# Norm seam: mean squares on token partitions by small matmuls, squares tile by tile, projections closed by output tile, x stored where it is kept

## The chip, the cores and the metric

The kernel runs on one core of one Trainium2 chip. The metric is the device time of one execution in microseconds (us), where less is better. The core's engines work side by side, each through its own list of instructions, and wait for each other on semaphores: TensorE (PE in the profile, with its weight loads as PEld), VectorE (DVE), ScalarE (ACT), GpSimd (POOL) and SyncE (SP), whose list here issues the weight transfers. SBUF is the on-chip memory; PSUM, in eight banks, takes what TensorE computes.

## The reference, cut to what matters

Two networks follow each other. The first has two layers, each with a half feed-forward, a mixer (Fourier in the first, retention in the second) and another half feed-forward, on 256 tokens and 256 context tokens. The second has two layers, each with a group of three mixers and a search over 16384 experts, on the 256 tokens. Each part starts with a root mean square norm over the 1024 features of a token:

```
def _rmsnorm(h, g):
    y = h32 * lax.rsqrt(jnp.mean(h32 * h32, axis=-1, keepdims=True) + NORM_EPS)
    return (y * g)

def _modnorm(h, g, shift, scale):
    return _rmsnorm(h, g) * (1.0 + scale) + shift

def _ffn_half(h, g, shift, scale, gate, w_in, w_out):
    a, b = jnp.split(_modnorm(h, g, shift, scale) @ w_in, 2, axis=-1)
    return h + 0.5 * gate * ((jax.nn.silu(a) * b) @ w_out)
...
    for l in range(DEPTH):
        u = rmsnorm(x, ln1_w[l])
        proj = u @ w_in[l]
...
        x = x + merged @ w_out[l]
        x = x + peer_ffn(rmsnorm(x, ln2_w[l]), peer_wq[l], peer_subkeys[l], peer_u[l], peer_v[l])
    return rmsnorm(x, lnf_w)
```

All is in float32. A product of float32 matrices is made here of three matmuls in a rounded format: high part of the weights times high and low part of the input, and low part of the weights times high part of the input.

## The kernel before, in words

x lies in SBUF with features on the 128 partitions: eight feature tiles (d or m, `KD` = 8) of 512 tokens (256 tokens and 256 context tokens, two halves s) or, from the second layer's retention on, of 256 tokens. I call stages of 512 tokens wide and those of 256 narrow. The program is a list of stages written out by hand. Each engine goes through the stages in that order, and what one engine does next to another follows from semaphores alone.

Weights come in blocks of 1 MB (two halves of eight 128x128 tiles), through a ring of four buffers that SyncE fills: block b is requested when block b - 4 is used up (`block_done`). ScalarE rounds each half to the high part (L232, two buffers, so the rounding of a block waits until TensorE is through with the block two places earlier), and GpSimd makes the low part, the remainder, of each half (L260, `leave_rest`). TensorE waits for the remainders (`rest_done`). The three matmuls of a product are L244 to L246.

A `Project` stage multiplies a hidden input by its blocks and adds the result to x. Its loop runs over blocks, over the two input tiles k of a block and over the eight output tiles m, each of which has a PSUM bank for itself; in the last pass (last block, k = 1) each product closes one output tile (`out_done`), and VectorE adds that tile to x (L746, one instruction for 256 tokens) and reports it (`x_ready`).

A `Norm` stage follows. ScalarE squares x, two feature tiles at a time (L503). TensorE sums each squared tile over the features of 32-row groups, with a weight of ones (L534). VectorE copies the sums to SBUF (L553), and one matmul with a full square of ones (L537) puts the sum over all features on every partition, for every token. ScalarE takes the root (L508), for which it may have to load a function table (ACT_TABLE_LOAD), VectorE the reciprocal, into PSUM (L555). VectorE then scales tile after tile (L575, x times gain times reciprocal, into PSUM), ScalarE adds the shift and rounds (L520), and VectorE makes the remainder of the rounded tile (L564). The scaled tiles go through three PSUM banks, two to a bank (`group=2`), and VectorE makes the remainders one group late; ahead of the expert search through four banks, one to a bank. Between squares and root ScalarE rounds the next stage's block 0, and behind the root block 1 (`lead`). Ahead of the expert search VectorE first copies x away in two pieces (L551, `kept_input`), since its place is used for the rounded input; the experts' output is added to that copy.

There are twelve norms and eight projections. Ten norms follow a projection or the experts; one is at the start, and one follows a copy of the whole x between the two networks (L2736).

## Time and profile before

| what | value |
|---|---|
| median of 3 runs | 4942.17 us (4940.61 to 4943.07) |
| the profiled execution's own time | 4941.26 us |
| its span, first to last instruction | 4939.4 us |
| TensorE matmuls busy | 4507.5 us, 91% of the span |
| VectorE, ScalarE, GpSimd busy | 1574.3 us, 1752.6 us, 2803.5 us |
| mean granted TensorE clock | 0.937 of full speed |
| DMA | 648 MB, 131 GB/s over the span |

The span is 1.9 us shorter than the time of the same execution. Shares of busy time are averages over stages of different kinds. The granted clock of TensorE has two levels in this trace, 2.4 GHz (1.00) and 1.2 GHz (0.50).

### The profile page before, as it was taken

How to read it: one execution, taken by the hardware profiler on the slowest of the kernel's cores; microseconds unless marked ns; L12 is line 12 of the kernel's file. 1: busy time of each engine (PE TensorE's matmuls, PEld its weight loads, DVE VectorE, ACT ScalarE, POOL GpSimd, SP SyncE). 2: the span in 40 equal slices, each digit the busy share in tenths (PEclk: the TensorE clock that was granted, in tenths of full speed). 3: DMA queues.
4: the chain of work that ended last, by engine and by line, in shares of the span. 5: the costliest groups of instructions: out<-in, count | busy, mean ns of one | idle time of the engine just before them, and what ended most of it. 6: DMA issues, size and time to landing. Idle time of an engine off the chain costs nothing.

```text
span 4939.4 us, 72697 instructions
## 1 busy us (share of the span) xinstructions
PE 4507.5 (91%) x29978; PEld 4059.0 (82%) x29978; DVE 1574.3 (32%) x3005; ACT 1752.6 (35%) x2705; POOL 2803.5 (57%) x1354
## 2 busy tenths in 40 slices
PE   7998999999989898998867999999998866999999
PEld 5777777778878798977856999999977766999998
DVE  2211221031023232444578111112444678111112
ACT  3223322232143243441233444444441233444444
POOL 3343243344445276740467888887740467888886
PEclk9999999999999998988888999999987888999999
DMA  6624264222223144430130545545430130555544
GB/s 255 246 86 93 98 247 185 94 86 95 93 101 121 60 157 155 170 121 1 52 111 10 187 178 185 181 182 187 170 121 1 52 111 1 186 179 183 182 180 151
DMA packets 94371, 648.49 MB, mean 131 GB/s; under 512 B 9824, under 2 KB 16224, under 8 KB 16608
## 3 DMA queue, kind: packets, MB, share of 16 engines
q1 hardware_dynamic: 87120, 633.21, 34.9%
q10 hardware_dynamic: 7056, 12.49, 1.1%
q8 instruction: 146, 2.39, 0.2%
q14 instruction: 49, 0.40, 0.0%
HBM read 641.46 MB, written 4.19 MB: 131 GB/s over the span
## 4 chain that ended last, share of the span: by engine, by line
PE 83%; DVE 12%; ACT 2%; issue 1%; POOL 1%; DMA 1%; SPq 0%; DVEq 0%; ACTq 0%; POOLq 0%
PE ps L244 23%; PE ps L245 23%; PE ps L246 23%; PE ps L2529 3%; PE ps L399 1%; PE ps L1425 1%; PE ps L1456 1%; POOL ring_rest L260 1%; DVE arena L2091 1%; DVE x L746 1%; PE ps L1778 1%; PE ps L1825 1%; PE ps L988 1%; DMA arena<-in_mod_weights 1%; PE ps L1831 1%
## 5 line engine op out<-in xcount | busy, mean ns | idle before, releaser
L260 POOL TENSOR_TENSOR ring_rest<-ring,rounded 128x1024 fp32r<-128x1024 f32 x1032 | 2508.8, 2454 | 1621.1 <-ACT rounded L232 1353.0
L244 PE MATMUL ps<-part,rounded 128*128 128x256 f32 (+1 forms) x5760 | 1840.7, 320 | 104.5 <-DVE part L564 42.4
L245 PE MATMUL ps<-part,rounded 128*128 128x256 f32 (+1 forms) x5760 | 1828.4, 317 | 0.0
L246 PE MATMUL ps<-part,ring_rest 128*128 128x256 f32 (+1 forms) x5760 | 1826.4, 317 | 0.0
L244 PEld LDWEIGHTS ps<-part,rounded 128*128 128x128 f32 x5760 | 1112.5, 193 | 210.1 <-DVE part L564 40.7
L246 PEld LDWEIGHTS ps<-part,ring_rest 128*128 128x128 f32 x5760 | 1112.3, 193 | 69.2
L245 PEld LDWEIGHTS ps<-part,rounded 128*128 128x128 f32 x5760 | 1113.5, 193 | 66.8
L232 ACT ACTIVATE rounded<-ring 128x1024 fp32r<-128x1024 f32 x528 | 527.5, 1050 | 710.3 <-PE ps L246 702.8
L2651 ACT ACTIVATE rounded<-ring 128x1024 fp32r<-128x1024 f32 x504 | 531.5, 1055 | 378.8 <-DMA ring<-in_weights 371.7
L244 PE MATMUL ps<-x_parts,rounded 128*128 128x256 f32 x2304 | 654.9, 284 | 9.4 <-DVE x_parts L564 8.0
L245 PE MATMUL ps<-x_parts,rounded 128*128 128x256 f32 x2304 | 653.3, 284 | 0.0
L246 PE MATMUL ps<-x_parts,ring_rest 128*128 128x256 f32 x2304 | 653.3, 284 | 0.0
L244 PEld LDWEIGHTS ps<-x_parts,rounded 128*128 128x128 f32 x2304 | 443.8, 193 | 10.6 <-DVE x_parts L564 8.8
L245 PEld LDWEIGHTS ps<-x_parts,rounded 128*128 128x128 f32 x2304 | 443.8, 193 | 0.0
L246 PEld LDWEIGHTS ps<-x_parts,ring_rest 128*128 128x128 f32 x2304 | 443.6, 193 | 0.0
L2681 DVE TENSOR_TENSOR ps<-ps,arena 128x256 f32<-128x256 f32 x256 | 160.1, 625 | 674.1 <-ACT ps L2630 674.1
L2684 DVE TENSOR_TENSOR part<-ps,part 128x256 fp32r<-128x256 f32 x256 | 108.8, 425 | 525.8 <-ACT part L2636 525.8
L665 ACT ACTIVATE arena<-ps 128x512 f32<-128x512 f32 (+1 forms) x88 | 47.9, 544 | 617.8 <-PE ps L246 617.8
L2630 ACT ACTIVATE ps<-ps 128x256 f32<-128x256 f32 x256 | 94.2, 368 | 407.8 <-PE ps L246 407.8
L679 DVE TENSOR_TENSOR part<-ps,arena 128x512 f32<-128x512 f32 (+1 forms) x88 | 55.0, 625 | 565.2 <-ACT arena L665 565.2
L746 DVE SCALAR_TENSOR_TENSOR x<-ps,mods,x 128x256 f32<-128x256 f32 x80 | 31.9, 475 | 513.4 <-PE ps L246 513.4
L2177 POOL TENSOR_TENSOR part<-arena,part 128x1024 fp32r<-128x1024 f32 x6 | 14.4, 2402 | 284.2 <-ACT part L2157 284.2
(326 smaller groups left out, 4225.6 us busy)
## 6 DMA issues: line engine op xcount, KB each, us to landing
ring<-in_weights SPq DMA_DIRECT2D x528, 1024.0 KB, 4.8
arena<-in_mod_weights SPq DMA_DIRECT2D x72, 1024.0 KB, 7.8
arena<-bias_scratch ACTq DMA_DIRECT2D x2, 2048.0 KB, 9.2
bias_scratch<-arena ACTq DMA_DIRECT2D x1, 3072.0 KB, 32.1
x<-in_x SPq DMA_DIRECT2D x1, 2048.0 KB, 9.1
arena<-in_keys ACTq DMA_DIRECT2D x2, 1024.0 KB, 5.0
arena<-in_cst SPq DMA_DIRECT2D x1, 1216.0 KB, 29.7
arena<-in_expo ACTq DMA_DIRECT2D x1, 1024.0 KB, 5.0
```

The lines of the kernel that those rows point to most:

```text
L232: self.nc.scalar.activation(c.rounded[:, s % ROUNDED, half], c.ring[:, slot, half], ACT.Copy)\
L244: mm(out, w[0], a[0], start=start, stop=False)
L245: mm(out, w[0], a[1], start=False, stop=False)
L246: return mm(out, w[1], a[0], start=False, stop=stop)
L260: eng.tensor_tensor(c.ring_rest[:, slot, half], c.ring[:, slot, half], c.rounded[:, (self.s0 + r) % ROUNDED, half].bitcast(F32), ALU.subtr ...
L679: v.tensor_tensor(self.h[:, j, :], self.chip.ps[:, 2 * (j % 2) + 1, 0:self.t], self.silu[:, j % 2, :], ALU.mult)\
L746: last = self.nc.vector.scalar_tensor_tensor(c.x[:, m, cols], c.ps[:, m, cols], gate, c.x[:, m, cols], ALU.mult, ALU.add)
L2529: last = self.nc.tensor.matmul(self.chip.ps[:, n % self.BANKS, i * P:(i + 1) * P], self.hot[:, n % self.BUFS, 0, i], self.hot[:, n % self. ...
L2630: copy(self.hidden(r), c.ps[:, r % 2, 0:N], ACT.Gelu).then_inc(self.gelu_ready.sem, 1)
L2651: self.nc.scalar.activation(c.rounded[:, (self.s0 + r) % ROUNDED, half], c.ring[:, f % RING, half], ACT.Copy)\
L2681: v.tensor_tensor(gelu, gelu, self.gates[:, :, bass.ds(b, 1)].rearrange("p t a -> p (t a)"), ALU.mult)\
L2684: v.tensor_tensor(self.parts[1][:, r % 2, :], gelu, self.parts[0].bitcast(F32)[:, r % 2, :], ALU.subtract)\
```

## The change

In `Norm`: ScalarE first takes the root of a spare one-column value, then rounds the next stage's block 0, both ahead of the squares. Squares go tile by tile, and TensorE waits for each. In place of the one matmul with ones, one matmul for each group of 128 tokens (four in a wide stage, two in a narrow one) uses the sums as its weight and one column of ones as its input, so that the result has tokens on the partitions and one column for each group. Root and reciprocal (into SBUF) run on these four or two columns. A second set of as many matmuls uses a column of the reciprocals, broadcast, as weight and the identity as input, and so puts the reciprocal of every token on all partitions. ScalarE rounds the first half of block 1 between squares and root and the second half behind the root. Each scaled tile has a PSUM bank for itself, three or four in turn, and remainders are two tiles late.

In `Project`: in the last block the loop over output tiles is the outer one, and each output tile gets both its products, one for each k, at once; both remainders of that block are waited for ahead of it. Ahead of the expert search the projection writes x where it is kept, and the two copies are gone. A call at the end of `Project.act` that does nothing, since a norm has no blocks of its own, is taken out.

```diff
-    def round(self, act, j):
+    def round(self, act, j, halves=(0, 1)):
...
-        for h in range(2):
+        for h in halves:
...
-                 lead=None, group=2, slots=(4, 5, 6)):
+                 lead=None, slots=(4, 5, 6)):
         super().__init__(chip)
-        self.group, self.slots = group, slots
+        self.slots = slots
...
-        self.part, self.rt = small
+        self.groups = tokens // P
+        self.part, self.rt, self.inverse = small[0], small[1][:, 0:self.groups], small[1][:, P:P + self.groups]
...
-        self.squared = chip.signals("squared", 4)
+        self.squared = chip.signals("squared", KD)
...
-        n, at = divmod(i, self.group)
-        return self.chip.ps[:, self.slots[n % len(self.slots)], at * N:(at + 1) * N]
-
-    def group_end(self, i):
-
-        return i // self.group * self.group + self.group if self.parts else i + 1
+        return self.chip.ps[:, self.slots[i % len(self.slots)], 0:N]
+
+    def source(self, d, cols):
+        return kept_tile(self.kept, d) if self.kept else self.chip.x[:, d, cols]
...
+        spare = columns(c.vec, "spare")
+        nc.scalar.activation(spare, spare, ACT.Sqrt)
+        if self.next is not None and not self.first_mods:
+            self.next.lead(act, 1)
...
-        for d in range(0, KD, 2):
+        for d in range(KD):
             if early:
-                act.wait_ge(self.before.x_ready.sem, self.before.x_ready.at(d + 2))
-            nc.scalar.activation(self.sq[:, d:d + 2, :], c.x[:, d:d + 2, 0:self.t], ACT.Square)\
-                .then_inc(self.squared.sem, 1)
-        if self.next is not None and not self.first_mods:
-            self.next.lead(act, 1)
+                act.wait_ge(self.before.x_ready.sem, self.before.x_ready.at(d + 1))
+            nc.scalar.activation(self.sq[:, d, :], self.source(d, slice(0, self.t)), ACT.Square).then_inc(self.squared.sem, 1)
+        second = self.next is not None and not self.first_mods and self.next.split > 1
+        if second:
+            self.next.round(act, 1, halves=(0,))
         act.wait_ge(self.mean.sem, self.mean.at(1))
-        nc.scalar.activation(self.rt, c.ps[:, 1, 0:self.t], ACT.Sqrt, bias=columns(c.vec, "eps"), scale=1.0 / (D * self.TILE))\
+        nc.scalar.activation(self.rt, c.ps[:, 1, 0:self.groups], ACT.Sqrt, bias=columns(c.vec, "eps"), scale=1.0 / (D * self.TILE))\
             .then_inc(self.root.sem, 1)
-        if self.next is not None:
+        if second:
+            self.next.round(act, 1, halves=(1,))
+            self.next.led = ROUNDED
+        elif self.next is not None:
...
-                act.wait_ge(self.scaled.sem, self.scaled.at(self.group_end(i)))
+                act.wait_ge(self.scaled.sem, self.scaled.at(i + 1))
...
-            if d % 2 == 0:
-                pe.wait_ge(self.squared.sem, self.squared.at(d // 2 + 1))
+            pe.wait_ge(self.squared.sem, self.squared.at(d + 1))
             rows_ = slice(d % 4 * self.TILE, (d % 4 + 1) * self.TILE)
             last = mm(c.ps[rows_, 0, 0:self.t], c.ones[:, 0:self.TILE], self.sq[:, d, :], start=d < 4, stop=d >= 4)
         last.then_inc(self.summed.sem, 1)
         pe.wait_ge(self.part_kept.sem, self.part_kept.at(1))
-        mm(c.ps[:, 1, 0:self.t], c.ones, self.part, start=True, stop=True).then_inc(self.mean.sem, 1)
+        tokens = [slice(g * P, (g + 1) * P) for g in range(self.groups)]
+        for g in range(self.groups):
+            last = mm(c.ps[:, 1, g:g + 1], self.part[:, tokens[g]], c.ones[:, 0:1], start=True, stop=True)
+        last.then_inc(self.mean.sem, 1)
+        pe.wait_ge(self.inverted.sem, self.inverted.at(1))
+        for g in range(self.groups):
+            last = mm(self.rstd[:, tokens[g]], self.inverse[:, g:g + 1].broadcast_to([P, P]), c.ident, start=True, stop=True)
+        last.then_inc(self.spread.sem, 1)
...
-        for tiles, kept in self.kept or ():
-            nc.vector.tensor_copy(kept, c.x[:, tiles, 0:self.t])
         dve.wait_ge(self.summed.sem, self.summed.at(1))
         nc.vector.tensor_copy(self.part, c.ps[:, 0, 0:self.t]).then_inc(self.part_kept.sem, 1)
         dve.wait_ge(self.root.sem, self.root.at(1))
-        link(nc.vector.reciprocal(self.rstd, self.rt))
+        nc.vector.reciprocal(self.inverse, self.rt).then_inc(self.inverted.sem, 1)
+        dve.wait_ge(self.spread.sem, self.spread.at(1))
...
-            dve.wait_ge(self.rounded.sem, self.rounded.at(self.group_end(i)))
+            dve.wait_ge(self.rounded.sem, self.rounded.at(i + 1))
...
-        lag = (len(self.slots) - 2) * self.group
+        lag = 2
         for i, (d, s) in enumerate(self.tiles):
             cols = slice(s * N, (s + 1) * N)
             gain = self.gain[:, d:d + 1] if self.mod is None else self.mods[:, 3 * self.mod + 1, d, s:s + 1]
-            reused = i - len(self.slots) * self.group
-            if self.parts and reused >= 0:
-                dve.wait_ge(self.input_split.sem, self.input_split.at(self.group_end(reused)))
-            last = nc.vector.scalar_tensor_tensor(self.scaled_tile(i), c.x[:, d, cols], gain, self.rstd[:, cols],
+            if self.parts and i >= len(self.slots):
+                dve.wait_ge(self.input_split.sem, self.input_split.at(i - len(self.slots) + 1))
+            last = nc.vector.scalar_tensor_tensor(self.scaled_tile(i), self.source(d, cols), gain, self.rstd[:, cols],
                                                   ALU.mult, ALU.mult)
             last.then_inc(self.scaled.sem, 1)
...
-            if self.parts and i + 1 == self.group_end(i) and i >= lag:
-                for j in range(i + 1 - self.group - lag, i + 1 - lag):
-                    rest_of(j)
+            if self.parts and i >= lag:
+                rest_of(i - lag)
...
-        for j in range(self.blocks):
-            whi, wlo = self.weights(j)
+        def ready(j, k):
+            pe.wait_ge(c.rest_done[k], self.split_count(j))
+            if self.hidden:
+                pe.wait_ge(self.hidden.h_split.sem, self.hidden.h_split.at(2 * j + k + 1))
+
+        def add(j, k, m, first=False, last=False):
+            w, i = self.weights(j), k * KD + m
+            return self.product(c.ps[:, m, 0:self.t], [x[:, i, :] for x in w], self.inp(2 * j + k), first, last)
+
+        for j in range(self.blocks - 1):
             for k in range(2):
-                pe.wait_ge(c.rest_done[k], self.split_count(j))
-                if self.hidden:
-                    pe.wait_ge(self.hidden.h_split.sem, self.hidden.h_split.at(2 * j + k + 1))
-                first, last = j == 0 and k == 0, j == self.blocks - 1 and k == 1
-
+                ready(j, k)
+                first = j == 0 and k == 0
                 for m in (*range(4, KD), *range(4)) if first else range(KD):
                     if self.hidden and first and m == 0:
                         pe.wait_ge(self.hidden.h_ready.sem, self.hidden.h_ready.at(KF))
-                    i = k * KD + m
-                    out = self.product(c.ps[:, m, 0:self.t], (whi[:, i, :], wlo[:, i, :]), self.inp(2 * j + k), first, last)
-                    if last:
-                        out.then_inc(self.out_done.sem, 1)
-            if last:
-                pe.wait_ge(self.out_done.sem, self.out_done.at(KD))
-                pe.sem_inc(c.block_done, 1)
-            else:
-                out.then_inc(c.block_done, 1)
+                    out = add(j, k, m, first=first)
+            out.then_inc(c.block_done, 1)
+        for k in range(2):
+            ready(self.blocks - 1, k)
+        for m in range(KD):
+            add(self.blocks - 1, 0, m)
+            add(self.blocks - 1, 1, m, last=True).then_inc(self.out_done.sem, 1)
+        pe.wait_ge(self.out_done.sem, self.out_done.at(KD))
+        pe.sem_inc(c.block_done, 1)
...
-                last = self.nc.vector.scalar_tensor_tensor(c.x[:, m, cols], c.ps[:, m, cols], gate, c.x[:, m, cols],
+                to = kept_tile(self.kept, m) if self.kept else c.x[:, m, cols]
+                last = self.nc.vector.scalar_tensor_tensor(to, c.ps[:, m, cols], gate, c.x[:, m, cols],
                                                            ALU.mult, ALU.add)
...
+def kept_tile(kept, d):
+
+    return next(x[:, d - tiles.start, :] for tiles, x in kept if tiles.start <= d < tiles.stop)
...
     return Norm(chip, chip.x[:, :, N:], chip.at(G_SQ, KD, N), small, N, 2, gain=gain, parts=expert_input(chip), kept=kept_input(chip),
-                group=1, slots=(4, 5, 6, 7))
...
-        stages += [merge, Project(chip, tiles_of(merge.parts), KD, N),
+        stages += [merge, Project(chip, tiles_of(merge.parts), KD, N, kept=kept_input(chip)),
```

ScalarE around the norm that opens the second layer (its squares start near 975 us), before:

```order
L232 ACTIVATE rounded<-ring 128x1024 x22
L503 ACTIVATE arena<-x 128x1024 x4
L232 ACTIVATE rounded<-ring 128x1024 x2
L508 ACT_TABLE_LOAD
L508 ACTIVATE arena<-ps,vec 128x512
L232 ACTIVATE rounded<-ring 128x1024 x2
L520 ACTIVATE part_58<-ps,mods 128x256 x16
L665 ACT_TABLE_LOAD
```

and with the change, where L494 is the root of the spare value, L508 the square, L513 the root and L528 the shift:

```order
L232 ACTIVATE rounded<-ring 128x1024 x22
L494 ACT_TABLE_LOAD
L494 ACTIVATE vec<-vec 128x1
L232 ACTIVATE rounded<-ring 128x1024 x2
L508 ACTIVATE arena<-x 128x512 x8
L232 ACTIVATE rounded<-ring 128x1024
L513 ACTIVATE arena<-ps,vec 128x4
L232 ACTIVATE rounded<-ring 128x1024
L528 ACTIVATE part_58<-ps,mods 128x256 x16
```

The two halves of block 0 and the table load have moved ahead of the squares, and one half of block 1 ahead of the root.

VectorE from the projection's stores to the split loop of the expert norm in the second network's first layer (near 2485 us), before:

```order
L746 SCALAR_TENSOR_TENSOR x<-ps,x 128x256 x8
L551 COPY arena<-x 128x1792
L551 COPY mods<-x 128x256
L553 COPY arena<-ps 128x256
L555 RECIPROCAL ps<-arena 128x256
L575 SCALAR_TENSOR_TENSOR ps<-x,vec,ps 128x256 x3
L564 SCALAR_TENSOR_TENSOR x_parts<-ps,x_parts 128x256
L575 SCALAR_TENSOR_TENSOR ps<-x,vec,ps 128x256
L564 SCALAR_TENSOR_TENSOR x_parts<-ps,x_parts 128x256
```

and with the change, where L763 is the store of x, L565 the copy of the sums, L567 the reciprocal, L587 the scaling and L577 the remainder:

```order
L763 SCALAR_TENSOR_TENSOR arena<-ps,x 128x256 x7
L763 SCALAR_TENSOR_TENSOR mods<-ps,x 128x256
L565 COPY arena<-ps 128x256
L567 RECIPROCAL arena<-arena 128x2
L587 SCALAR_TENSOR_TENSOR ps<-arena,vec,ps 128x256 x3
L577 SCALAR_TENSOR_TENSOR x_parts<-ps,x_parts 128x256
L587 SCALAR_TENSOR_TENSOR ps<-arena,vec,ps 128x256
L577 SCALAR_TENSOR_TENSOR x_parts<-ps,x_parts 128x256
L587 SCALAR_TENSOR_TENSOR ps<-arena,vec,ps 128x256
```

The copies of x are gone, the last tile of x goes to `mods` at once, and the reciprocal has two columns.

TensorE from the last product of the projection ahead of that wide norm to the next stage's first matmul, before:

```order
L244 MATMUL ps<-part_61,rounded 128x512
L245 MATMUL ps<-part_62,rounded 128x512
L246 MATMUL ps<-part_61,ring_rest 128x512
L534 MATMUL ps<-arena,cst 32x512 x8
L537 MATMUL ps<-arena,cst 128x512
L244 MATMUL ps<-part_58,rounded 128x512
```

and with the change, where L541 sums the squares:

```order
L244 MATMUL ps<-part_61,rounded 128x512
L245 MATMUL ps<-part_62,rounded 128x512
L246 MATMUL ps<-part_61,ring_rest 128x512
L541 MATMUL ps<-arena,cst 32x512 x8
L546 MATMUL ps<-cst,arena 128x1 x4
L550 MATMUL ps<-cst,arena 128x128 x4
L244 MATMUL ps<-part_58,rounded 128x512
```

The matmul with 512 columns has become four with one column and four with 128.

## Rows read from the trace of the kernel before

**Rows 1.** The page's chain that ended last, shares by engine.

```profile
PE 83%; DVE 12%; ACT 2%; issue 1%; POOL 1%; DMA 1%; SPq 0%; DVEq 0%; ACTq 0%; POOLq 0%
```

**Rows 2.** Time lines of a wide seam: start us, us, engine, line [idle <-releaser].

```profile
446.55 0.39 PE L246 MATMUL ps<-part,ring_rest 128*128 128x512 f32 x1
...
448.69 1.06 ACT L503 ACTIVATE arena<-x 128x1024 f32<-128x1024 f32 x1 [0.51 <-DVE x L746]
...
450.97 0.69 DVE L553 COPY arena<-ps 128x512 f32<-128x512 f32 x1 [2.31 <-PE ps L534]
...
451.72 1.12 PE L537 MATMUL ps<-arena,cst 128*128 128x512 f32 x2 [0.87 <-DVE arena L553]
452.88 0.69 ACT L508 ACTIVATE arena<-ps,vec 128x512 f32<-128x512 f32 x1 [1.83 <-PE ps L537]
453.60 3.36 DVE L555 RECIPROCAL ps<-arena 128x512 f32<-128x512 f32 x1 [1.94 <-ACT arena L508]
457.00 6.36 DVE L575 SCALAR_TENSOR_TENSOR arena<-x,mods,ps 128x256 f32<-128x256 f32 x16
```

**Rows 3.** Time lines of TensorE and VectorE in an expert norm.

```profile
2487.49 1.66 PE L534 MATMUL ps<-arena,cst 128*32 128x256 f32 x16
...
2487.96 2.02 DVE L551 COPY arena<-x 128x1792 f32<-128x1792 f32 x1 [0.16 <-DVEq L750]
2489.89 2.09 DVE L551 COPY mods<-x 128x256 f32<-128x256 f32 x1
2491.91 0.41 DVE L553 COPY arena<-ps 128x256 f32<-128x256 f32 x1
...
2495.41 1.27 DVE L575 SCALAR_TENSOR_TENSOR ps<-x,vec,ps 128x256 f32<-128x256 f32 x3
```

**Rows 4.** Time lines of VectorE and TensorE behind the norm after retention.

```profile
1734.22 1.66 DVE L575 SCALAR_TENSOR_TENSOR ps<-x,mods,ps 128x256 f32<-128x256 f32 x4
...
1736.55 0.58 PE L244 MATMUL ps<-part,rounded 128*128 128x256 f32 x1 [4.67 <-DVE part L564]
...
1740.29 0.58 PE L244 MATMUL ps<-part,rounded 128*128 128x256 f32 x1 [1.31 <-POOL ring_rest L260]
```

**Rows 5.** Time lines of VectorE and TensorE in the norm ahead of retention.

```profile
1377.12 0.87 DVE L575 SCALAR_TENSOR_TENSOR ps<-x,mods,ps 128x256 f32<-128x256 f32 x2
...
1377.26 0.58 PE L244 MATMUL ps<-part,rounded 128*128 128x256 f32 x1 [0.56 <-DVE part L564]
```

**Rows 6.** Time lines, then groups by shape (busy us, mean ns), of small operations.

```profile
131.90 0.95 PE L413 MATMUL ps<-cst,arena 128*128 128x8 f32 x8
...
2510.13 1.05 PE L2329 MATMUL ps<-arena 128*128 128x128 f32 x8
...
L1583 DVE RECIPROCAL arena<-arena x32: 177/178/179, 2178.4 to 3721.0; 128x4 f32<-128x4 f32 x32
...
L1484 ACT ACTIVATE arena<-arena 128x4 f32<-128x4 f32 x8 | 1.6, 202 | 2.1 <-DVE arena L1571 1.8
```

**Rows 7.** Stretches: us, busy PE, PEld, DVE, ACT, POOL, then granted clock.

```profile
1728.50:1736.00 7.50, 2.55 (x18) 0.77 (x18) 4.60 (x8) 6.38 (x10) 5.07 (x3) 0.99 0.38 141
1737.00:1745.00 8.00, 6.69 (x31) 6.33 (x31) 3.90 (x10) 1.68 (x4) 3.23 (x2) 0.50 0.01 2
```

**Rows 8.** Time lines of TensorE and ScalarE in the norm behind the experts.

```profile
3440.62 0.70 PE L537 MATMUL ps<-arena,cst 128*128 128x256 f32 x2 [0.60 <-DVE arena L553]
...
3441.25 1.28 ACT L508 ACT_TABLE_LOAD   x1
3442.55 0.47 ACT L508 ACTIVATE arena<-ps,vec 128x256 f32<-128x256 f32 x1
```

**Rows 9.** Time line of GpSimd at a narrow projection's last block.

```profile
1718.15 4.76 POOL L260 TENSOR_TENSOR ring_rest<-ring,rounded 128x1024 fp32r<-128x1024 f32 x2 [1.00 <-ACT rounded L232]
```

**Rows 10.** Time lines of GpSimd and VectorE in the second network's mixers.

```profile
2067.94 4.78 POOL L260 TENSOR_TENSOR ring_rest<-ring,rounded 128x1024 fp32r<-128x1024 f32 x2 [1.59 <-ACT rounded L232]
...
2070.27 6.55 DVE L1725 RECIPROCAL arena<-arena 128x1024 f32<-128x1024 f32 x1 [21.03 <-ACT arena L1712]
```

19 lines of the change are left out of this document (12 added, 7 removed).

## The prediction

> **What bounds the kernel now.** I read the chain that ended last first: it is 83% TensorE and 12% VectorE [rows 1]. Matrix work is therefore the floor, and this change takes none of it away. The seams, where one stage ends and the next begins, are the places where TensorE stands still and other engines carry the chain, so I read the time lines of the eleven norms on that chain. The twelfth, at the start of the program, waits for modulation weights from memory, and its new steps have slack behind that wait.
>
> A wide seam (512 tokens) is in [rows 2]. The projection's last matmul starts at 446.55 and ends at 446.94. The last Square starts at 448.69, because VectorE, given all output tiles within 5 us, is late with x. The sums are copied at 450.97, the full sum starts at 451.72, the square root at 452.88, the reciprocal at 453.60 and the scaling at 457.00. From the projection's end to the scaling that is 10.06 us, and the reciprocal alone is 3.36 of them. Four norms are like this, with their projections ending near 447, 553, 979 and 1361 us.
>
> In a narrow seam (256 tokens) the same steps are shorter: from the copy of the sums to the scaling 3.50 us [rows 3]. In the two norms ahead of the expert search two copies of x stand on VectorE in front of it [rows 3]: the sums end at 2489.15 (2487.49 + 1.66), but their copy starts only at 2491.91. Behind a narrow seam the next stage starts 2.33 us after the scaling [rows 4], and in three places stalls after a few matmuls for GpSimd's remainder of the second block: 1.31 us in [rows 4], 0.74 and 0.50 in the other two.
>
> **The change, step by step, on a wide seam.** Closing by output tile: the last tile's two halves arrive at the projection's end, so VectorE needs 0.12 us of hop and 0.87 for two updates (the two-instruction row of [rows 5]), and x is whole about 1.0 us after the end. ScalarE's four-element row, 0.20 us, and its 1024-element Square, 1.06 us [rows 2, 6], give 0.63 us for a 512-element Square by a straight line. The Square then ends 1.65 us after the projection, and with the 1.22 us that lie between a Square's end and the copy of the sums today (449.75 to 450.97) the copy starts 2.87 us after it, against 4.03 now: 1.16 saved. From that copy to the scaling today is 6.03 us. New are: the copy 0.69 (unchanged), four one-column matmuls, the root on four columns 0.20, the reciprocal on four columns 0.18 [rows 6], four 128-column matmuls, and six hops that sum to 0.46 (0.04 to 0.12 each in [rows 2]). The matmuls have near twins [rows 6]: four with 8 columns and a full weight load took 0.95 us, four with 128 columns 1.05. That makes 3.53 us, 2.50 saved. Together 3.66 a seam, four times: **14.6 us**.
>
> The matmul prices hold at full clock. In [rows 7] the granted clock is 0.99 over the 7.5 us behind a narrow projection's end, and 0.50 behind that; the new matmuls end 4 us after the projection in a narrow seam and 6.3 in a wide one. I take full clock. At half clock the pair costs 2.0 us more in a wide and 0.95 in a narrow seam, over four wide and six narrow ones 13.7 us: one bound. The other is the same time as now, no cheaper.
>
> **Narrow seams.** Ahead of the copy about 0.5 us goes (x 0.3, at less than half of the 0.7 of a wide seam, where 16 updates queue instead of 8; Square 0.2 by the same straight line). From copy to scaling: 0.41 + 0.48 + 0.20 + 0.18 + 0.53 + 0.46 = 2.26 against 3.50, so 1.24 saved. The norms at 1729 and 1944 gain 1.75 each, the last one 1.5. The norm that follows a copy of the whole x has no projection ahead and a half clock already: 0.9. In the norm behind the first layer's experts ScalarE today rounds a block and loads a table between the squares and the root: the sum is there at 3441.32, the load runs from 3441.25 and the root starts at 3442.55 [rows 8], 1.1 late. The change puts the load and that block's rounding ahead of the squares. There they fill idle time, except here, where ScalarE works for the experts almost to their end: I set 0.4 for it, between nothing and the load's 1.28. With 1.24 from copy to scaling that makes 2.0. Sum: **7.9 us**.
>
> What a load costs is where a rule and a row part. The row is 1.28 us, and the root starts 0.02 behind it [rows 8]. The Trainium skill, page "ScalarE: Activation LUTs", section "What ACT_TABLE_LOAD costs", states 1283 ns plus a drain of about 1380 ns for each switch. By the page the early load would hold the experts' squares some 1.4 us longer and the whole sum would be 30.4 instead of 31.8; the row shows no drain, and I go by the row.
>
> **Expert norms (two).** The copies go, because the projection stores x where it is kept; that store has the same shape as now. The sums' copy moves from 2491.91 to 2489.27, 2.64 saved; tilewise squares give 0.2, the rest 1.24: 4.1 each, **8.2 us**.
>
> **The split loop.** With one tile to a bank the first remainder follows three scalings instead of four, and TensorE's first tile comes at about 1.7 us instead of 2.33 or 2.09: 0.6 + 0.4 + 0.4, and 0.1 on each of two wide norms: **1.6 us**. Block rounding begins ahead of the squares, so GpSimd is through the first block before the seam and with the second about when its first matmul could run: I take the three stalls as gone, **2.5 us** (none gone is the bound). Against it: with three banks and a lag of two, each scaling waits for the remainder issued just ahead of it on the same engine. That costs the overlap of the two, 0.48 against a pitch of 0.39, and a hop of about 0.04: 0.12 a tile. TensorE hides it where it has 12 matmuls a tile pair to do; ahead of retention it has three and waits for VectorE today (0.56 us each time, [rows 5]), so there 13 tiles and a longer tail cost **1.8 us**.
>
> **The last block.** TensorE now needs both halves of a projection's last block at once. With 512 tokens a block lasts 11 us and hides it. With 256 tokens it lasts 5.7: the second half's remainder ends at 1722.91 [rows 9], and the last block's first matmul, 48 matmuls of 0.119 ahead of the end near 1728.4, could start at 1722.7. About 0.3 us, four projections: **1.2 us** lost.
>
> Sum: 14.6 + 7.9 + 8.2 + 1.6 + 2.5 - 1.8 - 1.2 = 31.8 us. The profiled execution took 4941.3 us (span 4939.4), 0.9 under the median of the runs, so 4909.5 by that execution; I forecast **4910**.
>
> **Rivals.**
> - *The small matmuls are slow, or the clock is low for longer afterwards.* For it: every seam falls to half clock today, and the matmuls behind it start at that level. Against it: the late fall in [rows 7]. It gives back up to 13.7 us: 4924.
> - *The seam becomes too short for the clock to fall.* The gap of [rows 4] shrinks from 8.1 us (1728.4 to 1736.55) to about 5.8. Behind it 8 us run at the low level today [rows 7], at half rate, so up to 4 are lost; I set 2.6 for each of five narrow seams, 13 in all: 4897. The Trainium skill, page "TensorE: Matmul & The Clock Gate", section "What's actually happening", says that the low rate is the default and that activity releases it; by that rule the little matmuls in the gap would help. The rows show that sums and one matmul in the gap did not stop the fall, so I give this little.
> - *A reciprocal from SBUF to SBUF is caught by GpSimd's remainders*, as the 256-element copy of [rows 3] was (2.09 us; its neighbour with 1792 elements took 2.02). At half a remainder, 1.2 us, in ten norms: 12 us back, 4922. Against it: a reciprocal of 1024 elements beside running remainders took 6.55 us, 6.4 ns an element like those that write PSUM [rows 10].
> - *Slower: rounding in front of the squares.* After the change ScalarE waits for the next stage's first weight block and for the projection's second last block before it may square anything; squares, sums and everything behind queue there. In a narrow seam it has about 0.9 us to spare: that block ends 5.7 us ahead of the projection's end, the rounding takes 2.0, eight Squares 0.42 each, and the last x comes 0.6 behind the end. Past that each microsecond costs one in nine seams; it decides from 4.4 us late on (0.9 + 31.8 / 9). Against it: that block's load is issued two blocks earlier, 11 us.
> - *It doesn't do what it says*: the three stalls stay (2.5), the narrow seams' x gains nothing (1.5), and half-clock prices hold (13.7). That leaves some 14 us: 4927.
>
> **Numbers.** A measurement of this kernel tells 0.2%, 9.9 us, from no change. Forecast as reckoned, 4903 to 4917: 0.58. Slow small matmuls or longer low clock: 0.18. Clock held: 0.10. Reciprocal caught: 0.04. Little of it works: 0.07, half of that within 0.2%. Slower by the rounding: 0.03. The range 4897 to 4927 takes in the first four. Faster 0.90, same 0.07, slower 0.03.
>
> **What would show it.** Behind the change the scaling should start 6.4 us (wide), 4.0 (narrow) and 4.2 (expert) after the projection's last matmul; reciprocals should take 0.18 and roots 0.20; the one-column and 128-column groups about 1 us at four and 0.5 at two; no waits for GpSimd behind the norms at 1729, 1957 and 3443, but one of 0.3 ahead of the last block of four projections; the retention norm's split loop should last 1.8 longer. I am wrong if a 256-token seam holds a new wait on ScalarE ahead of its squares, or if TensorE at half clock behind the seams takes back what the chain gave.

## The result, and the profile after

The changed kernel takes 4928.65 us (median of 7 runs, 4913.05 to 4931.47) against 4942.17 for the kernel before in the same comparison: a ratio of 0.997, 95% interval 0.996 to 0.9979. That is 13.5 us, where 32 were forecast, and outside the range of 4897 to 4927. The profiled execution of the changed kernel took 4929.94 us with a span of 4928.1.

The seams did nearly what was forecast. The time lines of the wide seam whose projection ends at 550.58 (550.19 + 0.39), to be read beside [rows 2]; columns: start us, us, engine, line [idle <-releaser]:

```profile
550.19 0.39 PE L246 MATMUL ps<-part,ring_rest 128*128 128x512 f32 x1
...
551.53 0.63 ACT L508 ACTIVATE arena<-x 128x512 f32<-128x512 f32 x1 [0.73 <-DVE x L763]
...
553.36 0.69 DVE L565 COPY arena<-ps 128x512 f32<-128x512 f32 x1 [1.87 <-PE ps L541]
...
554.11 1.05 PE L546 MATMUL ps<-cst,arena 128*128 128x1 f32 x8 [0.85 <-DVE arena L565]
555.20 0.26 ACT L513 ACTIVATE arena<-ps,vec 128x4 f32<-128x4 f32 x1 [2.10 <-PE ps L546]
555.50 0.18 DVE L567 RECIPROCAL arena<-arena 128x4 f32<-128x4 f32 x1 [1.44 <-ACT arena L513]
555.73 1.16 PE L550 MATMUL ps<-cst,arena 128*128 128x128 f32 x8 [0.57 <-DVE arena L567]
556.93 1.27 DVE L587 SCALAR_TENSOR_TENSOR ps<-x,mods,ps 128x256 f32<-128x256 f32 x3 [1.25 <-PE ps L550]
```

The scaling starts 6.35 us after the projection; 6.4 was forecast, 10.04 was the figure of this seam before. The expert norm, beside [rows 3], has no copies of x left, and the scaling comes 4.08 us after the projection, which ends at 2481.1 (before 8.07, forecast 4.2):

```profile
2481.17 0.43 DVE L763 SCALAR_TENSOR_TENSOR mods<-ps,x 128x256 f32<-128x256 f32 x1 [0.29 <-PE ps L246]
2482.83 0.42 DVE L565 COPY arena<-ps 128x256 f32<-128x256 f32 x1 [1.23 <-PE ps L541]
2484.24 0.17 DVE L567 RECIPROCAL arena<-arena 128x2 f32<-128x2 f32 x1 [0.99 <-ACT arena L513]
2485.22 1.27 DVE L587 SCALAR_TENSOR_TENSOR ps<-arena,vec,ps 128x256 f32<-128x256 f32 x3 [0.81 <-PE ps L550]
```

Where did the rest go? I took the start of each L244 matmul in both traces, in order, and subtracted: the lead of the changed kernel. It grows to 22.5 us by the end of the second network's first input projection (L246, 2119.1 in the changed kernel). Then come attention and RWKV, whose code is untouched, and behind them the lead is 7.5. In the second layer the same stages take it from 13.7 to 7.1. Stretches from the input projection's last matmul to the first three-product matmul behind RWKV, the kernel before, then the changed one (columns: us, busy us of PE, PEld, DVE, ACT, POOL, granted clock, DMA share, GB/s):

```profile
2141.60:2413.20 271.60, 232.84 (x1290) 193.22 (x1291) 146.08 (x269) 83.45 (x219) 43.00 (x26) 0.79 0.07 28
3623.60:3901.40 277.80, 240.32 (x1289) 196.15 (x1290) 146.97 (x269) 83.60 (x219) 42.99 (x26) 0.77 0.07 27
```

```profile
2119.10:2405.70 286.60, 248.54 (x1290) 203.64 (x1291) 146.69 (x269) 83.99 (x219) 42.97 (x26) 0.74 0.07 26
3609.90:3894.30 284.40, 247.08 (x1290) 202.39 (x1291) 147.08 (x269) 84.02 (x219) 42.99 (x26) 0.75 0.07 27
```

The same instructions, and VectorE, ScalarE and GpSimd equally busy to within 0.7 us; only TensorE is busy longer, by 15.7 and 6.8 us, at a lower granted clock. One matmul group shows it, eight score matmuls of one attention unit, in the kernel before and in the changed one:

```profile
2200.26 1.99 PE L1425 MATMUL ps<-arena 64*128 64x256 f32 x8
```

```profile
2181.74 3.78 PE L1442 MATMUL ps<-arena 64*128 64x256 f32 x8
```

The low level (0.50, 1.2 GHz) begins in places where the kernel before kept the high one (1.00, 2.4 GHz). Before the RWKV preparation of the first layer TensorE waits for ScalarE equally long in both kernels, and only in the changed one is the clock low behind it (in the second layer it is low there in both). The matmul behind that wait, in the kernel before and in the changed one:

```profile
2143.27 0.45 PE L1686 MATMUL ps<-arena,ring 64*128 64x256 f32 x1 [1.67 <-ACT arena L1856]
```

```profile
2120.78 0.45 PE L1703 MATMUL ps<-arena,ring 64*128 64x256 f32 x1 [1.68 <-ACT arena L1873]
```

The stretches behind it and in the scores of attention, kernel before, then the changed one (the granted clock is the third number from the end):

```profile
2143.30:2150.10 6.80, 6.80 (x34) 5.01 (x35) 3.08 (x5) 4.81 (x10) 0.00 (x0) 1.00 0.43 158
2166.00:2196.50 30.50, 23.40 (x81) 17.12 (x82) 17.66 (x40) 11.81 (x55) 10.02 (x9) 0.50 0.09 38
2196.70:2215.00 18.30, 18.30 (x91) 12.17 (x91) 13.58 (x32) 14.56 (x57) 5.56 (x5) 1.00 0.00 1
```

```profile
2121.90:2128.50 6.60, 6.60 (x19) 5.02 (x19) 3.15 (x5) 3.13 (x8) 0.00 (x0) 0.50 0.22 91
2145.80:2196.80 51.00, 45.35 (x134) 29.82 (x134) 25.11 (x62) 21.23 (x92) 12.82 (x12) 0.50 0.07 30
```

### The profile page after: what moved, and what is told of

Same layout as the page of the kernel before. It is cut to its first block, busy times and chain, and to the rows that moved or that the text cites. A ratio compares the mean times of both kernels' runs of the same rounds, so it can differ in the third digit from the quotient of the medians.

```text
span 4928.1 us, 72992 instructions
## 1 busy us (share of the span) xinstructions
PE 4534.2 (92%) x30090; PEld 4089.3 (83%) x30090; DVE 1550.8 (31%) x3001; ACT 1764.8 (36%) x2766; POOL 2802.4 (57%) x1354
## 4 chain that ended last, share of the span: by engine, by line
PE 85%; DVE 11%; ACT 2%; issue 1%; POOL 1%; DMA 1%; SPq 0%; DVEq 0%; ACTq 0%; POOLq 0%
PE ps L244 23%; PE ps L245 23%; PE ps L246 23%; PE ps L2551 3%; PE ps L399 1%; PE ps L1442 1%; PE ps L1473 1%; DVE arena L2108 1%; PE ps L1795 1%; POOL ring_rest L260 1%; PE ps L1842 1%; PE ps L1005 1%; DMA arena<-in_mod_weights 1%; PE ps L1454 1%; PE ps L1848 1%
## 5 line engine op out<-in xcount | busy, mean ns | idle before, releaser
L244 PE MATMUL ps<-part,rounded 128*128 128x256 f32 (+1 forms) x5760 | 1839.0, 319 | 82.0 <-DVE part L2216 22.4
L246 PE MATMUL ps<-part,ring_rest 128*128 128x256 f32 (+1 forms) x5760 | 1825.7, 317 | 0.0
L244 PEld LDWEIGHTS ps<-part,rounded 128*128 128x128 f32 x5760 | 1111.7, 193 | 184.7 <-issue 27.5
L246 PEld LDWEIGHTS ps<-part,ring_rest 128*128 128x128 f32 x5760 | 1111.0, 193 | 69.1
L244 PE MATMUL ps<-x_parts,rounded 128*128 128x256 f32 x2304 | 654.9, 284 | 4.8 <-DVE x_parts L577 3.4
L246 PE MATMUL ps<-x_parts,ring_rest 128*128 128x256 f32 x2304 | 653.3, 284 | 0.0
L244 PEld LDWEIGHTS ps<-x_parts,rounded 128*128 128x128 f32 x2304 | 443.7, 193 | 5.6 <-DVE x_parts L577 3.8
L246 PEld LDWEIGHTS ps<-x_parts,ring_rest 128*128 128x128 f32 x2304 | 443.6, 193 | 0.0
L677 ACT ACTIVATE arena<-ps 128x512 f32<-128x512 f32 (+1 forms) x88 | 47.9, 544 | 617.8 <-PE ps L246 617.8
L763 DVE SCALAR_TENSOR_TENSOR x<-ps,mods,x 128x256 f32<-128x256 f32 x80 | 35.8, 480 | 506.9 <-PE ps L246 506.9
```

The costliest lines, as they stand in the source:

```text
L244: mm(out, w[0], a[0], start=start, stop=False)
L246: return mm(out, w[1], a[0], start=False, stop=stop)
```

## The experiments

Theory A: the level of the clock in those stages is chance, execution by execution. B: the change slows them by a mechanism of its own. After the first four runs A fell in its strong form and B by the numbers of the pair with extra matmuls, and C took the place of A: the level depends on where a stage happens to lie against the times at which the clock may change, a place that belongs to the kernel. D, which took the place of B: the shorter seams cause it, wherever the stage lies. "A1" and "A2" are the two stretches above (attention and RWKV of the first and second layer), "rest" the span without them, from one profiled execution each. A ratio is to the kernel before in the same comparison (4939.5 to 4942.2 us).

| kernel | median us | ratio to before (95%) | span | A1 | A2 | rest |
|---|---|---|---|---|---|---|
| before | 4942.17 | | 4939.4 | 271.7 | 277.9 | 4389.9 |
| changed | 4928.65 | 0.997 (0.996 to 0.9979) | 4928.1 | 286.6 | 284.4 | 4357.0 |
| after_again | 4926.40 | 0.9971 (0.9961 to 0.998) | 4924.7 | 284.7 | 284.5 | 4355.5 |
| before_wait3 | 4954.11 | 1.003 (1.0018 to 1.0041) | 4952.3 | 284.4 | 277.9 | 4390.1 |
| before_wait6 | 4954.19 | 1.0028 (1.0017 to 1.0039) | 4950.2 | 284.4 | 277.9 | 4388.0 |
| after_wait3 | 4919.39 | 0.9959 (0.9945 to 0.9972) | 4917.6 | 284.1 | 278.1 | 4355.4 |
| after_wait6 | 4929.40 | 0.9976 (0.9965 to 0.9986) | 4927.8 | 284.4 | 284.4 | 4359.1 |
| before_busy | 4950.89 | 1.002 (1.0011 to 1.0029) | 4949.0 | 284.7 | 274.2 | 4390.1 |
| after_busy | 4904.14 | 0.9932 (0.9918 to 0.9945) | 4902.3 | 273.5 | 271.1 | 4357.7 |
| before_busy2 | 4924.44 | 0.9966 (0.9954 to 0.9978) | 4921.1 | 268.4 | 264.1 | 4388.6 |
| after_busy2 | 4877.25 | 0.987 (0.9855 to 0.9885) | 4875.6 | 260.4 | 261.0 | 4354.1 |
| before_small | 4936.96 | 0.9993 (0.9984 to 1.0002) | 4935.5 | 278.0 | 277.7 | 4379.8 |
| after_by_half | 4911.87 | 0.9945 (0.9931 to 0.9958) | 4911.6 | 277.1 | 277.7 | 4356.8 |
| by_half_busy2 | 4879.44 | 0.9881 (0.9866 to 0.9896) | 4876.6 | 260.4 | 264.2 | 4352.0 |
| after_round_late | 4924.46 | 0.997 (0.9958 to 0.9982) | 4921.4 | 278.1 | 277.9 | 4365.5 |
| after_busy_norms | 4895.98 | 0.9908 (0.9893 to 0.9923) | 4892.8 | 274.2 | 274.7 | 4343.9 |
| after_busy_scan | 4869.11 | 0.9854 (0.9839 to 0.987) | 4872.5 | 264.2 | 264.0 | 4344.3 |
| hybrid_busy | 4873.04 | 0.986 (0.9845 to 0.9875) | 4872.7 | 264.1 | 268.4 | 4340.3 |

The last column is the finding: the versions of the kernel before with unedited norms lie at 4388 to 4390, those of the changed one with unedited norms and projections at 4354 to 4359, while A1 and A2 jump.

**The changed kernel again** (no edit). 

> The changed kernel once more, nothing edited. In its first profile the seams gave 32.9 us, close to the forecast 31.8, but the two stretches of attention and RWKV in the second network, whose code is unchanged, gave 14.7 and 7.1 us back while the granted clock stood at 0.50 for longer there. Theory A (the clock level in those stretches is not fixed by the kernel): in this execution the low stretches lie elsewhere, the 14.7 is not repeated to within 3 us, and the times spread over 10 us or more again (4913 to 4931 so far). Theory B (the change slows those stages by a mechanism of its own): both losses are there again, 14.7 and 7.1 within 2 us, and the times lie near 4929.

Ten runs from 4911.95 to 4930.82. A1 is 284.7, 13.0 above the kernel before, and the low stretches of the changed kernel's first profile are there at the same times:

```profile
2121.90:2128.50 6.60, 6.60 (x19) 5.03 (x19) 3.13 (x5) 3.14 (x8) 0.00 (x0) 0.50 0.22 89
2145.80:2196.80 51.00, 45.35 (x134) 29.82 (x134) 25.12 (x62) 21.22 (x92) 12.82 (x12) 0.50 0.08 31
```

So the loss mostly repeats, as B said; A is wrong for the bulk of it, though two of the changed kernel's 17 runs came out some 15 us lower (4911.95 and 4913.05).

**A delay between the networks.** A part of the copy L2758 of x is made twice, here three tiles:

```
+        link(nc.vector.tensor_copy(c.x[:, 0:3, 0:N], chip.at(B_U, KD, N)[:, 0:3]))
         nc.vector.tensor_copy(c.x[:, :, 0:N], chip.at(B_U, KD, N)) ...
```

> The changed kernel with three of eight tiles of x copied a second time between the two networks (the whole copy takes 2.46 us, so this holds everything behind it by about 0.95 us). The second execution of the unchanged changed kernel showed the low stretches of attention again (51.2 us long, the 14.7 us loss 11.1 to 13), so theory A's execution-to-execution chance fell, and the loss belongs to the kernel. Theory C: it belongs to where the stage lies against the times at which the clock may change, so a delay of 0.95 us moves the time by something other than +0.95, between -12 and +12 us, and the profile shows attention's low stretches begin elsewhere or last another length. Theory D: it belongs to the change's own shorter seams, whatever the time at which attention starts: +0.95 us and the same low stretches, shifted.

> As the run with three tiles, but six copied twice, about 1.9 us of delay between the networks. Theory C: a time change unlike +1.9 and unlike twice that of three tiles; at least one of the two is faster than the changed kernel despite its added work. Theory D: +1.9 us, low stretches as before.

> The kernel before with six tiles of x copied twice between the networks, about 1.9 us of delay. Theory C: the kernel before had a good place for the first layer's attention (30.7 us at the low clock, against 51.2 with the change), so a delay is more likely to cost than to give: between +2 and +14 us. Theory D: +1.9 us.

> The kernel before with three tiles of x copied twice between the networks, about 0.95 us of delay. With six tiles it went from 4940 to 4954, the changed kernel stayed at 4929; with three the changed kernel went to 4919. Theory C (place on the clock): again a change unlike the delay, anywhere from 0 to +16 us; the worth of the change at equal delay (13.5 at none, 25 at six tiles) differs again by 5 us or more from at least one of the two, and the four pairs scatter about what the seams alone gave, 32.9. Theory D: +0.95 us.

The delays were not those I had reckoned (why is told in the last section). In the kernel before the added copy took 0.95 us with three tiles and 0.96 with six, about 1.0 with its hop each time; in the changed one six tiles moved the end of the whole copy by 1.0 and three by next to nothing. Equal delays gave equal times: 1.0 us made the kernel before 14 us slower, twice over, by an A1 of 284.4. D fails on that, C holds; after_wait6 alone, whose stretches are nearly those of after_again, would fit both. In the changed kernel, three tiles made 7 to 9 us of difference with no delay worth the name, by A2; so less than my delay moves a stage to another place, too (how little, the next section shows). A1 in before_wait3, then A1 and A2 in after_wait3:

```profile
2141.10:2425.50 284.40, 247.06 (x1290) 202.40 (x1290) 147.07 (x269) 84.04 (x219) 43.01 (x26) 0.75 0.07 27
```

```profile
2118.70:2402.80 284.10, 246.10 (x1290) 201.18 (x1290) 146.53 (x269) 84.01 (x219) 42.99 (x26) 0.75 0.07 27
3606.20:3884.20 278.00, 242.44 (x1290) 198.16 (x1290) 146.05 (x269) 83.68 (x219) 43.00 (x26) 0.76 0.08 27
```

At this pair the change is worth 34.7 us (4954.11 less 4919.39), at the other 24.8, at none 13.5. The code of the norms is the same in all three.

**Matmuls in idle time, attention.** Nothing uses their results:

```
+        def keep_busy(n, bank):
+            for _ in range(n):
+                nc.tensor.matmul(ps[:, bank, 0:P], chip.ident, chip.ident, start=True, stop=True)
...
+        keep_busy(4, 7)     # ahead of the RWKV preparation
...
+        keep_busy(26, 6)    # ahead of the wait for the compressed keys
```

> The kernel before, plus 4 and 26 matmuls of 128 columns in each attention stage at the two places where TensorE waits (1.7 us ahead of the RWKV preparation, about 6 to 9 us ahead of the first scores); their results are used by nothing and overwritten. Theory A: the granted clock stays at 1.00 through the scores of attention, where it was 0.50 for 30.7 us (first layer) and 27.3 us (second), and since TensorE is what those stages wait for, each gives 5 to 12 us: 4918 to 4932. Theory B, and the rival that attention is not bound by TensorE: within 0.2% of 4942.

> The changed kernel with the same idle-time matmuls in its attention stages. Theory A: with the clock kept up in both kernels the difference between them is what the seams gave, 25 to 34 us, not 13.5; so 4888 to 4905, and the spread of the times gets smaller. Theory B: the difference to the kernel before with the same matmuls stays 10 to 17 us.

The changed kernel gained 22 to 25 us, as A said; the kernel before lost 9 to 10 where A said a gain: its clock fell a little later, at the scores of another unit, and A1 became 284.7. The worth of the change came out at 46.8, outside both theories' numbers; keeping the clock at one place isn't holding it.

**And in the RWKV scan**, 6 matmuls ahead of the last masks (`l_kept`), 2 ahead of `x2_kept`, 2 ahead of `w1_kept`, in both kernels. 

> The kernel before with the overwritten matmuls in the idle times of attention and ahead of the RWKV scan's state steps (none in the norms). Attention and RWKV then stand at 1.00 for most of the time in both kernels, so the difference between this and the next should be what the seams alone give. If the clock of those stages is the whole cause of the miss: 28 to 37 us, this one at 4908 to 4925. Rival, some of the miss lies in the seams or elsewhere: 10 to 22 us.

> The changed kernel with the same matmuls. The scan's part gave 19 us in the run with the norms' matmuls too, so 4879 to 4890; spread of the times under 12 us. Its difference to the one before is the point: 28 to 37 us if the clock of attention and RWKV is the cause of the miss, 10 to 22 if not.

47.2 us between them, more than either theory's number, because A1 and A2 still differ by 11.1 in all. Outside them the difference is 34.4 (4388.57 less 4354.13), within the 28 to 37. after_busy2 itself came out 2 us below its range. The two kernels' stretches, before_busy2 first:

```profile
2140.40:2408.80 268.40, 235.23 (x1390) 191.52 (x1390) 148.22 (x269) 83.79 (x219) 43.17 (x26) 0.84 0.08 28
3619.00:3883.20 264.20, 231.94 (x1391) 191.16 (x1391) 148.11 (x269) 83.44 (x219) 43.17 (x26) 0.85 0.08 29
```

```profile
2117.90:2378.30 260.40, 227.23 (x1391) 186.96 (x1390) 148.18 (x269) 83.79 (x219) 43.17 (x26) 0.87 0.08 29
3581.30:3842.40 261.10, 228.85 (x1390) 189.37 (x1390) 148.49 (x269) 83.20 (x219) 43.17 (x26) 0.86 0.08 29
```

Fewer microseconds go with a higher clock in every row shown.

**One part alone: the small matmuls** in the kernel before (L546, L550, root and reciprocal on 4 or 2 columns). 

> The kernel before with one part of the change alone: the mean squares by one-column matmuls, a root and a reciprocal on 4 or 2 columns, and the spreading matmuls; squares in pairs, projection order, rounding order and copies stay as before. By the forecast's terms 2.50 us in each of four wide norms and 1.24 in each of seven others, 18.7 in all: scaling 7.5 us after the projection's last matmul in a wide seam (now 10.06), and 4923 if the clock elsewhere stays as it was. Theory A allows up to 20 us of other sign in attention and RWKV, so its verdict is read from the seams. Rival (the small matmuls pay at half clock): 1 us or less gained a wide seam.

The total is not told apart from the kernel before, as A1 went from 271.7 to 278.0. The rest fell by 10.1, not 18.7, and the scaling in the wide seams came 8.61, 8.40, 8.66 and 7.73 us after the projection. In three of the four the seam was long enough that the clock fell before the spreading matmuls; the seam near 977 us, then the one near 1357:

```profile
983.19 2.08 PE L546 MATMUL ps<-cst,arena 128*128 128x128 f32 x8 [0.71 <-DVE arena L565]
...
1363.68 1.16 PE L546 MATMUL ps<-cst,arena 128*128 128x128 f32 x8 [0.70 <-DVE arena L565]
```

That is the half-clock rival at work, in part: it expected a gain of 1 us or less, and the wide seams gained 1.45 to 2.4. The whole change escapes it in three of four wide seams; that this is because its other parts make the seam shorter is argued from the two times above.

**One part undone: projections closed by halves again.** Project's loop as before, all else as changed. 

> The changed kernel with the projections closed as before (second half of the last block over all eight tiles, then end). By the terms: the Square ends 2.8 us after the projection in a wide seam where it now ends at 1.58, and 1.13 to 1.48 in a narrow one (now 0.91 to 0.97); if the spreading matmuls then fall into the low clock they take up to 2.0 us instead of 1.2. Scaling 7.6 to 8.4 us after the projection in a wide seam (now 6.4), and the short waits ahead of the last block of narrow projections (0.6 to 0.8 in the lead of one kernel over the other) are gone: in sum 4 to 8 us lost at the seams. The total is that plus what theory C allows in attention and RWKV, -12 to +12.

> The same, with the projections closed as before (second half last). Without these matmuls that edit made the changed kernel 15 us faster, all of it and more in attention and RWKV; the seams lost 2.9 up to the retention stage and got 2.2 back at narrow ones. If the 15 us were the clock's: within 4 us of the changed kernel with these matmuls. Rival, closing by output tile costs something of its own: 10 us or more faster than it.

The total fell by 14.5 to 16.8 us; in the profiled spans A1 and A2 give 16.3 and the rest 0.2, where 4 to 8 were expected to be lost. With the clock kept up the two orders are 2.2 us apart, and their runs overlap. So closing by output tile gained nothing: it brings the scaling forward by 0.6 to 1.7 us in each wide seam (7.14 to 8.07 without it), 4.0 in all, but by the lead of one kernel over the other 1.0 of that is left at 1450 us, and the four narrow projections cost 2.5.

**One part undone: first block rounded behind the squares**, the second whole behind the root:

```
-        if self.next is not None and not self.first_mods:
-            self.next.lead(act, 1)
         ... squares ...
+        if self.next is not None and not self.first_mods:
+            self.next.lead(act, 1)
```

> The changed kernel with ScalarE rounding the next stage's first weight block behind the squares again, and the second block whole behind the root. By the forecast's terms GpSimd is then later with the second block and the stalls behind the narrow seams (1.31, 0.74 and 0.50 us before) come back, and in the norm behind the first layer's experts the root waits for the rounding: 2 to 4 us at the seams. In the other norms the rounding lies in the time in which the sums are copied and added and delays the root by nothing to 0.7 us. Rival: rounding in front of the squares brought nothing; seams equal within 0.5 us in all.

The rest rose by 8.5, more than twice what was expected; the total fell, by A1 and A2 (15.2). The stalls are back, two at each of the three places, 6.8 us in all; here the third place:

```profile
3433.93 0.58 PE L244 MATMUL ps<-part,rounded 128*128 128x256 f32 x1 [1.31 <-POOL ring_rest L260]
3436.24 0.58 PE L244 MATMUL ps<-part,rounded 128*128 128x256 f32 x1 [1.30 <-POOL ring_rest L260]
```

**Faster versions.** After the sums, the one-column and the spreading matmuls of each norm, 3, 2 and 7 `keep_busy` matmuls; then those of the scan too; then projections of 256 tokens by halves and only those of 512 by output tile.

> The changed kernel with the matmuls in attention's idle times (4904 alone) and, in every norm, 3 + 2 + 7 more of 128 columns in TensorE's idle times: behind the sums, behind the one-column matmuls and behind the spreading ones; all overwritten. If the low clock behind the seams is released by activity in the gap, the 65 us at 0.50 behind eleven seams shrink by half or more and 10 to 30 us go: 4875 to 4894. If matmuls this sparse do not hold the clock, 4900 to 4910, with a small loss where they delay the ones behind them.

> The changed kernel with the matmuls in the idle times of attention and of the norms (4896), and 6 + 2 + 2 more in each of the RWKV scan's waits ahead of the four steps with the state, where the clock falls for 34 us in each of four scans. If that fall is caused by the gaps of 0.7 to 3.2 us ahead of it, half of the 34 us comes back, up to 9 us a scan: 4860 to 4885. If the small matmuls of the scan themselves do not hold the clock: 4890 to 4900.

> The fastest so far (matmuls in attention, norms and scan, 4869), with the projections of 256 tokens closed by halves again and those of 512 by output tile. At a narrow seam the wait ahead of the last block costs 0.6 to 0.8, and closing by tile gives 0.3, so 1 to 2 us in four projections: 4860 to 4872 with what the clock adds. Rival: no difference beyond the clock's, either sign.

The norms' matmuls took 13.8 off the rest (the total, 4895.98, lies 2 us above its range), and the 8 us behind the seam of [rows 7] stand at full clock:

```profile
1719.00:1727.00 8.00, 8.00 (x69) 8.00 (x68) 3.51 (x9) 2.34 (x5) 0.00 (x0) 1.00 0.01 2
```

The scan's took another 27 by the medians, 20 by the profiled spans. This version beats both kernels: 4869.11, 0.9854 of the kernel before. The hybrid's rest is 4.0 lower still, but A2 drew 4.4 more, and its total, 1 us above its range, is not told apart from 4869.

## Why the prediction was wrong, step by step

**The step that failed** is the one that opened it: "Matrix work is therefore the floor, and this change takes none of it away", with a sum of terms from seams alone. Matrix work is no fixed floor here. Attention and RWKV were put at no change, without a reason; they cost 21.6 us (549.5 before, 571.1 after), because TensorE's clock stood low for longer in them: at 0.50 for 291.8 us, where it had been 243.9. An estimate from these two: 47.9 us more at half rate cost up to 24. The rival with a low clock priced it behind the new matmuls and in the seams, not in stages further on. Outside those stages the time fell by 32.9 (4389.9 less 4357.0), where the sum said 31.8. That these are so close is partly luck: the stalls, with the clock behind narrow seams, gave 7.8 where 2.5 were put, and that made up for the last block, the split loop and the norm behind the copy, all of which came out worse than forecast.

**Is the clock the cause?** Shown: the lost time lies in stages with the same instructions, at TensorE alone, with a lower granted clock, and on the same wait of 1.67 us in the first layer the clock fell in one kernel and not in the other; a copy of 1.0 us does as much to the kernel before; extra matmuls in idle time bring it back. The Trainium skill, page "TensorE: Matmul & The Clock Gate", section "What's actually happening", says that the monitor behind the gate runs free of the kernel's start, so that it matters where work falls in its time. The traces agree that the place matters, but the two profiled executions of the changed kernel fell and rose at the same times from 50 to 2398 us.

The place can be read from the traces. In each of the 20 stretches without extra matmuls in attention, take the time from the last rise of the granted clock ahead of the stretch to its start (for A1 of before_wait3, from 2049.07 to 2141.17):

| from the last rise to the start, us | stretch, us | which |
|---|---|---|
| 91.59 and 91.67 | 278.0 and 278.1 | A1 of before_small and after_round_late |
| 91.77 | 271.7 | A1 of before |
| 92.05 to 92.12 | 284.3 to 284.5 | A1 of before_wait3, before_wait6 and after_wait6; A2 of changed, after_again and after_wait6 |
| 92.18 to 92.41 | 277.7 to 278.1 | A2 of before, before_wait3, before_wait6, before_small, after_wait3, after_by_half and after_round_late |
| 92.91 to 92.92 | 284.1 to 286.6 | A1 of changed, after_again and after_wait3 |
| 92.98 | 277.1 | A1 of after_by_half |

In the two large groups an equal distance gives an equal time to 0.4 us, in either kernel and either layer, and less than 0.1 us of distance lies between the 284 and the 278. The low stretches begin equally far behind the start, too: 3.5 and 27.4 us. In A1 of before_wait3, then in A2 of the changed kernel:

```profile
2144.70:2151.40 6.70, 6.70 (x17) 4.18 (x16) 4.70 (x9) 4.02 (x9) 0.00 (x0) 0.50 0.08 34
2168.60:2195.80 27.20, 23.08 (x79) 16.80 (x80) 14.88 (x40) 11.49 (x54) 7.04 (x7) 0.50 0.12 47
```

```profile
3613.40:3620.20 6.80, 6.80 (x17) 4.27 (x16) 4.85 (x9) 4.16 (x9) 0.00 (x0) 0.50 0.12 45
3637.30:3664.50 27.20, 23.12 (x79) 16.84 (x80) 14.85 (x40) 11.52 (x54) 6.99 (x7) 0.50 0.11 45
```

So the slow times do not go with the change: the kernel before takes 284.4 at the distance of the changed kernel, and versions of the changed one take 278 near the distance that the second layer of the kernel before has. One gap is left: no version of the kernel before stood at 92.9, where A1 of the changed kernel lost its 15 us; there only after_by_half's 277.1, at 92.98, speaks for the place. With the extra matmuls of attention and scan it is the same (268.4 at 91.70 and 91.76, 264.0 to 264.2 at 92.31 to 92.63, 260.4 at 92.90 and 92.97), so the 11.1 us between before_busy2 and after_busy2 are places, too. The 271.7 of the kernel before is the only one of its kind, a lucky place that the change lost. Open: what brings a version to its distance. It is not the added delay as such: A1 of before_wait3 and before_wait6 started at 2141.2 and 2139.1, no later in the span than without the delay, and the distance grew by 0.33 us where the copy took 1.0.

**Wide chain.** Right: scaling at 6.35, 6.41 and 6.56 against 6.4. In the first seam 7.07, since the clock fell inside it. Up to the next stage's first matmul the lead grew by 3.2, 3.8, 3.9 and 3.4, together 14.3 of 14.6.

**Prices of the small operations.** Groups of four took 1.05 and 1.16 (forecast 0.95 and 1.05), groups of two 0.61 and 0.71 (0.48 and 0.53), the root 0.26 (0.20), the reciprocal 0.17 to 0.18 as said. No reciprocal was caught by GpSimd.

**Narrow and expert norms.** Scaling at 4.14 and 4.08 (4.0 and 4.2), at the last norm 4.41. The norm behind the experts gained 2.10 (2.0): the load is early, and ScalarE's next instruction, at 3424.92, stands 0.02 behind its end. The row bears out the choice of a load without a drain:

```profile
3423.62 1.28 ACT L494 ACT_TABLE_LOAD   x1
3424.92 0.20 ACT L494 ACTIVATE vec<-vec 128x1 f32<-128x1 f32 x1
```

The norm behind the copy of the whole x gained 0.06, not 0.9: the copy took 2.46 us where it took 1.23 before (last section).

**Stalls, and the clock behind narrow seams.** All three stalls went. The lead grew behind the next stage's first matmul by 3.7, 2.7 and 1.4 us at the three places, 7.8 where 2.5 were forecast, because the low clock there ended sooner, too: the stretches that answer to [rows 7] stand at 0.89 and 0.89, where the second was 0.50. Here the clock gave what the rival "too short for the clock to fall" had priced.

```profile
1716.50:1724.00 7.50, 4.54 (x32) 3.39 (x33) 4.40 (x11) 4.79 (x10) 4.66 (x2) 0.89 0.34 141
1724.00:1732.00 8.00, 8.00 (x62) 8.00 (x61) 3.45 (x9) 1.58 (x4) 0.00 (x0) 0.89 0.01 2
```

**Retention's split loop.** Cost 2.4 by the lead (13.74 to 11.35), 1.8 forecast. Against [rows 5], TensorE's wait for VectorE rose from 0.56 to 0.81 a time:

```profile
1364.03 0.58 PE L244 MATMUL ps<-part,rounded 128*128 128x256 f32 x1 [0.81 <-DVE part L577]
```

**The last block.** Too small: TensorE stands still for 0.37 to 0.48 us in each of four narrow projections, and the lead falls by 0.6 to 0.7 at each, 2.6 in all, where 1.2 were forecast; the hybrid, without them, has a rest 4.0 lower.

```profile
1920.65 0.36 PE L244 MATMUL ps<-part,rounded 128*128 128x256 f32 x1 [0.48 <-POOL ring_rest L260]
```

**Slower by the rounding** did not come: in the narrow seams the squares end 0.91 to 0.97 after the projection (1.24 at the last norm), with no wait for ScalarE's rounding.

## What to carry to other kernels

A seam that gets shorter moves everything behind it against the rises and falls of TensorE's clock; in stages that alternate between short waits and matmuls that was worth up to 15 us a stage here, more than the 13.5 that the change gave in the total. So compare such changes by the stretches that they touch. One pair of totals is not enough: three pairs, each with the same edit in both kernels or none, gave 13.5, 24.8 and 34.7 for the same seams. Overwritten matmuls in TensorE's idle time were worth more (59 us on top of the change) than the change (13.5).

## What the runs showed of the hardware that was not expected

A copy of the whole x by VectorE from SBUF to SBUF took as long as if it had waited for GpSimd's instruction to end. With the rounding moved ahead, GpSimd's remainders run beside the copy; it takes 2.46 us, against 1.23 when GpSimd is idle. The changed kernel, then the one with the rounding late:

```profile
1930.89 4.65 POOL L260 TENSOR_TENSOR ring_rest<-ring,rounded 128x1024 fp32r<-128x1024 f32 x2 [10.50 <-ACT rounded L232]
...
1934.16 2.46 DVE L2758 COPY x<-arena 128x2048 f32<-128x2048 f32 x1 [0.16 <-DVEq L599]
```

```profile
1935.16 1.23 DVE L2752 COPY x<-arena 128x2048 f32<-128x2048 f32 x1 [0.16 <-DVEq L593]
```

GpSimd ends at 1935.54, and the copy 1.08 later. The Trainium skill, page "SBUF — State Buffer", section "Who interferes with whom", says that the port pair shared by VectorE and GpSimd is an exclusive lock; the trace agrees to 0.15 us. It is also why three more tiles cost no delay in the changed kernel: they took up the time in which the whole copy would have waited. Not every copy is held: that one of three tiles, 768 elements, took 0.95 us beside GpSimd and 0.95 without it, the one of six tiles 2.21 and 0.96.

A1 and A2 without extra matmuls in attention fell near three values in ten executions: 277.1 to 278.1 (ten stretches), 284.1 to 286.6 (nine) and once 271.7. The distances in the table above tell them apart; why just these levels is open.
